# Products that nobody reads between the steps of a block inversion

**Profiler page.** The page is one execution under the profiler, slowest core; times in us unless marked ns, Lnnn a source line. Parts: engine busy times, 40 slices in busy tenths (PEclk is TensorE's granted clock), DMA queues, the critical chain, the costliest instruction groups (busy, mean ns, idle before and its releaser), DMA issues.

```text
span 1635.3 us, 23766 instructions
## 1 busy us (share of the span) xinstructions
PE 1576.9 (96%) x9226; PEld 1300.8 (80%) x9226; DVE 1276.9 (78%) x1072; ACT 953.1 (58%) x758; POOL 134.0 (8%) x87
## 2 busy tenths in 40 slices
PE   8979999999898899999999999999999999999996
PEld 6967589898686657888888888888888888888885
DVE  5954369543549657889889889889889889889888
ACT  6731244333113135768768768768768768777775
POOL 0010089000035110000000000000000000000000
PEclk9996999999999999999999999999999999999998
DMA  8102365556103065999999999999999999999993
GB/s 308 58 3 105 116 222 175 182 181 205 38 1 129 1 228 203 376 342 351 356 365 343 373 356 337 368 358 335 373 356 340 366 356 342 372 360 331 371 368 112
DMA packets 189639, 427.70 MB, mean 262 GB/s; under 512 B 6929, under 2 KB 49041, under 8 KB 175250
## 3 DMA queue, kind: packets, MB, share of 16 engines
q1 hardware_dynamic: 188722, 424.28, 72.5%
q0 software_dynamic: 576, 2.10, 0.4%
q10 hardware_dynamic: 288, 0.59, 0.1%
HBM read 425.89 MB, written 1.05 MB: 261 GB/s over the span
## 4 chain that ended last, share of the span: by engine, by line
PE 87%; DVE 9%; issue 2%; ACT 2%; DMA 0%; DVEq 0%; POOL 0%; ACTq 0%; POOLq 0%
PE ps L2017 38%; PE ps L2009 18%; PE ps L1280 7%; PE ps L1468 3%; PE ps L1268 3%; PE ps L455 3%; PE ps L1978 2%; PE ps L433 2%; PE ps L1994 2%; PE ps L574 2%; DVE split L1241 1%; DVE split L523 1%; DVE ring L1707 1%; PE ps L1496 1%; DVE ring L1790 1%
## 5 line engine op out<-in xcount | busy, mean ns | idle before, releaser
L1893 DVE TENSOR_TENSOR split<-ring,split 128x2048 fp32r<-128x2048 f32 x339 | 775.0, 2289 | 120.6 <-ACT split L1887 120.3
L1887 ACT ACTIVATE split<-ring 128x2048 fp32r<-128x2048 f32 x339 | 649.6, 1918 | 255.2 <-PE ps L2017 156.7
L2017 PE MATMUL ps<-split,xg_parts 128*128 128x512 f32 x2688 | 635.1, 392 | 1.4 <-DVE xg_parts L2174 0.6
L2017 PEld LDWEIGHTS ps<-split,xg_parts 128*128 128x128 f32 x2688 | 500.5, 188 | 106.8 <-issue 5.2
L2009 PE MATMUL ps<-split,ht_parts 128*128 128x512 f32 x1344 | 316.5, 391 | 0.0
L2009 PEld LDWEIGHTS ps<-split,ht_parts 128*128 128x128 f32 x1344 | 250.6, 188 | 51.1
L1241 DVE TENSOR_TENSOR split<-ring,split 128x2048 fp32r<-128x2048 f32 x33 | 95.1, 2887 | 64.6 <-ACT split L1236 64.6
L1236 ACT ACTIVATE split<-ring 128x2048 fp32r<-128x2048 f32 x33 | 63.2, 1915 | 115.3 <-PE ps L1280 75.8
L1280 PEld LDWEIGHTS ps<-xn_parts,split 128*128 128x128 f32 x1056 | 128.0, 192 | 1.2 <-DVE xn_parts L427 0.2
L1280 PE MATMUL ps<-xn_parts,split 128*128 128x256 f32 x1056 | 128.7, 283 | 0.0
L433 PE MATMUL ps<-consts 128*128 128x256 f32 (+1 forms) x212 | 74.5, 508 | 7.5 <-DMA vecs<-vecs_dram 7.5
(11 more groups left out here) (400 smaller groups left out, 1288.1 us busy)
## 6 DMA issues: line engine op xcount, KB each, us to landing
ring<-l_moe_w_gate_dram SPq DMA_DIRECT2D x114, 1024.0 KB, 5.2
ring<-l_moe_w_up_dram SPq DMA_DIRECT2D x113, 1024.0 KB, 5.4
ring<-l_moe_w_down_dram SPq DMA_DIRECT2D x112, 1024.0 KB, 5.5
ring<-l_w_in_dram SPq DMA_DIRECT2D x19, 1024.0 KB, 5.6
ring<-l_ffn_w_gate_dram SPq DMA_DIRECT2D x11, 1024.0 KB, 5.3
ring<-l_ffn_w_up_dram SPq DMA_DIRECT2D x11, 1024.0 KB, 5.2
ring<-l_ffn_w_down_dram SPq DMA_DIRECT2D x11, 1024.0 KB, 4.9
ring<-l_w_out_dram SPq DMA_DIRECT2D x4, 2048.0 KB, 11.3
```

Of the source, the lines that this page charges most:

```text
L1887: act.activation(split[:, n % 3, 0, :], raw, ACT.Copy).then_inc(hi_ready, 1)
L1893: dve.tensor_tensor(split[:, n % 3, 1, :], raw, split[:, n % 3, 0, :].bitcast(F32), ALU.subtract).then_inc(lo_ready, 1)
L2017: last = pe.matmul(ps[:, 2 + 2 * (u % 2) + (kind == "up"), :], xg_parts[:, a, 4 * half + j, :], w[:, b, j, :], start=half == j == a == b == 0,
```

**Old kernel.**

| | us |
|---|---|
| median of 3 runs | 1640.79 |
| lowest and highest run | 1637.59, 1641.04 |
| the profiled execution | 1637.14 |
| its span | 1635.3 |
| TensorE busy in it | 1576.9 (96%) |
| VectorE busy | 1276.9 (78%) |
| ScalarE busy | 953.1 (58%) |

**Reference program.**

```python
def rwkv7_step(state, inp):
    r_t, w_t, k_t, v_t, a_t, b_t = inp
    sa = jnp.einsum('bhvk,bhk->bhv', state, a_t)
    state = (state * w_t[:, :, None, :] + sa[..., None] * b_t[:, :, None, :]
             + v_t[..., None] * k_t[:, :, None, :])
    return state, jnp.einsum('bhvk,bhk->bhv', state, r_t)

def rwkv7_mix(p, mu, w0, w2, a0, a2, g2, k_k, k_a, r_k, ln_w, ln_b):
    ...
    s0 = jnp.zeros((bsz, A_HEADS, A_HEAD_DIM, A_HEAD_DIM), f32)
    _, y = lax.scan(rwkv7_step, s0, xs)
    ...

def even_layer(x, norm_pre_mix, w_in, rwkv_p, gmlp_p, w_out, norm_post_mix,
               norm_pre_ffn, ffn_p, norm_post_ffn):
    p = rms_norm(x, norm_pre_mix) @ w_in
    ya = rwkv7_mix(p[..., :A_IN], *rwkv_p)
    yb = gmlp_mix(p[..., A_IN:], *gmlp_p)
    y = jnp.concatenate([ya, yb], axis=-1) @ w_out
    x = x + rms_norm(y, norm_post_mix)
    ...
```

**Patch.** In `pe_mix0`, calls of `keep_busy` are added: one product of 256 columns (two from level 3 on) after each `more_mats` in levels 2 to 4, into bank 2 or bank 0; two after the last `more_mats`; three in place of two ahead of the 64x64 products; and in the first chunk two of 256 columns ahead of the wait for the copied right-hand side and two of 512 columns ahead of the wait for its solution, into bank 5. Nothing else is changed.

```diff
                 else:
                     more_mats(2 * lev - 3)
+                    keep_busy(pe, 2, 1 if lev < 3 else 2, T)
                 for g in range(2):
                     pe.wait_ge(v_ready, 2 * (lev - 1) + g + 1)
...
                     last.then_inc(t_done, 1)
                 more_mats(2 * lev - 2)
+                if lev > 1:
+                    keep_busy(pe, 0, 1 if lev < 3 else 2, T)
...
             more_mats(7)
+            keep_busy(pe, 2, 2, T)
             pe.wait_ge(mat_ready, 18)
...
-            keep_busy(pe, 0, 2, T)
+            keep_busy(pe, 0, 3, T)
             pe.wait_ge(mat_ready, 20)
...
+                if c == 0:
+                    keep_busy(pe, 5, 2, T)
                 pe.wait_ge(rhs_ready, c + 1)
                 for h in range(NH):
                     m = 2 * h + c
                     last = pe.matmul(ps[:, 1, h * HD:(h + 1) * HD], inv_full[:, m, :],
                                      rhs_tok[:, h * HD:(h + 1) * HD], start=True, stop=True)
                 last.then_inc(sa_done, 1)
+                if c == 0:
+                    keep_busy(pe, 5, 2)
                 pe.wait_ge(sa_ready, c + 1)
```

**After the run.** Change in run time: -0.37%.

The changed kernel takes 1634.37 us (median of 7 runs, 1633.49 to 1637.23), the kernel before beside it 1641.04 us (median of 7 runs, 1637.59 to 1644.37). The ratio is 0.9963 with a 95% interval of 0.9950 to 0.9977: faster by 0.37%, about 6 us. To read the traces one thing has to be known: executions of one and the same kernel differ by several us here, and the mean granted clock of TensorE differs with them. The first trace of the kernel before (1637.14 us) is of one of its fastest executions, that of the changed kernel (1637.23 us) of one of its slowest, so both spans read 1635 us and the gain has to be looked for stretch by stretch, and in further traces.

The account below looks back on a forecast made before the run. Between 100 and 155 us the chain of waits was taken to run almost wholly through TensorE, so its time there is the kernel's. Gains of 8.7 us less 3.1 paid, about 5.5 us, gave 1635.4 us, range 1629.5 to 1642.

Parts of the forecast that it names:

- 8.7 us less 3.1 us paid: Whole change: 8.7 us gained if the clock holds (6.7 and 2), 3.1 us paid for added products (1.5 and 1.6).
- The ten products in levels 2 to 4 were counted as free: Levels 2 to 4: at most four added records (1.0 us) per half level, about what the pauses hold, so no cost.
- the 1 us that was forecast for them: Behind level 4: the three added products find no pause and cost 1.5 us, at about 0.25 us a record, two records each.
- 2 us were to be gained in the second half of the levels: The 10.02 us ahead of the 18.25 us stretch, mostly 32x32 products bound by issue: 2 us less if the clock holds.
- 6.7 us were to be gained: The 18.25 us of work at a clock of 0.58 would take about 11.5 us if the clock holds: 6.7 us less.
- the place that the forecast had named as a risk: Around L735 to L748: the clock might drop once more, leaving 2 to 3 us of gain.
- 1.6 us were to be paid in the first chunk: First chunk: added products of 1.0 and 2.0 us stand in waits of about 0.69 us each, 1.6 us over.
- The second chunk was left out: Second chunk: the forecast has no term for it; its low-clock stretch was read until 151 us.
- Nothing downstream takes the gain back: Behind the stretch: nothing waits for a transfer, so the gain of about 5.5 us reaches the end.

**Why the prediction came true in its sum, and where its steps missed.**

**The main cause.** The change makes the kernel about 6 us faster because TensorE runs at its full clock (2.4 GHz) in more of the first mixer (the inversion in levels, the join to 64x64 blocks together with the first chunk of 128 tokens, and the second chunk), and it pays about 3 us, by an estimate, for that. The mean granted clock of an execution rose from 0.977 (median of 47 runs of the kernel before) to 0.985 (median of 7 runs). What that is worth can be read from the kernel before alone: its 47 runs reach from 1631.2 us at a clock of 0.984 to 1645.4 us at 0.972, and a line through them (correlation -0.89) stands at 1640.5 us for 0.977 and falls by 1.12 us for each 0.001. At 0.985 it gives 1631.5 us, 9.0 us less; the changed kernel took 1634.4 us, so 2.9 us are the price of the added products. Both are estimates: the clock is rounded to 0.001, which alone is 0.6 us, 0.985 lies just beyond the fastest of the 47 runs, and a line fitted the other way (the clock by the time) falls by 1.43 us for each 0.001. That the mere number of added instructions, or the pauses that they move, do not give the gain was shown with the same 17 products cut to 8 columns: the mean clock was 0.975 and the time 0.22% above the kernel before (0.10% to 0.35%), with the longest pause of level 4 in the same place as in the changed kernel (2.11 us).

The Trainium skill, page "TensorE: Matmul & The Clock Gate", section "What's actually happening", says of this clock that "the default state is throttled, and activity releases the throttle", and that the number of slow products at the start of one and the same kernel differs from run to run. The traces agree, here in the middle of a kernel: in three executions of the unchanged one, the second chunk took 15.17, 19.46 and 20.80 us.

**The gain was forecast as 8.7 us less 3.1 us paid, 1635.4 us.** Measured: 1634.4 us, and about 9.0 less 2.9 by the line above. The sum came true in part by luck, since several terms missed and made up for each other: four products counted as free cost about 2 us, and a stretch that the forecast left out gave about 3 us.

- *The ten products in levels 2 to 4 were counted as free, hidden in pauses of about a microsecond.* For the six in levels 2 and 3 this held in the main. From the larger products in the middle of level 2 to those in the middle of level 4, three traces of the kernel before took 14.55, 16.07 and 15.32 us and two of the changed one 15.50 and 14.67 us, with 3.4 us of added records in them (0.63, 0.63, 1.06 and 1.06). In the first trace of each, the pauses behind these records shrank from 5.32 us (1.28, 1.09, 1.33, 1.62) to 2.88 us (0.67, 1.01, 0.64, 0.56). The four products of level 4 were not free. From there to the join it took 9.55, 9.83 and 7.68 us before and 11.67 and 12.85 us after, 3.2 us more on the mean, of which the two products behind level 4 account for the 1 us that was forecast for them. In level 4 the added records did not fill the pause but stood behind it, at the low clock (2.0 us for two products).
- *2 us were to be gained in the second half of the levels, the clock holding there.* It did not hold: in both traces of the changed kernel it fell behind a pause of 1.83 us that had moved between the larger products of level 4 (mean clock 0.85 and 0.70 from 119.4 to 130.6 us, 0.51 before). It was back at the full level by 127.2 and 127.0 us. So the size was about right all the same: without the pauses and the added records, the stretch from the middle of level 4 to the join took 8.4 us in the trace that the forecast was read from and 5.7 and 6.9 us after.
- *From the 64x64 products to the first chunk's end 6.7 us were to be gained, about 5 us after what is paid there.* This one held: 26.4 us in the trace that the forecast was read from, 22.0 and 18.7 us after. Eight dense records there took 3.78 us before and 1.99 us after. In the second of the two traces, where the clock held throughout, the five groups of products of this stretch took 10.0 us in place of 16.3. (The forecast took 11.5 us for what 18.25 us at a clock of 0.58 scale to; the plain product is 10.6.) In the first the clock fell once more in the first chunk, just behind the place that the forecast had named as a risk. But this stretch does not set the change apart: it took 21.5 us with the added products cut to 8 columns too, in a kernel that is slower than before.
- *1.6 us were to be paid in the first chunk.* At the full clock it was less: the step that multiplies by the inverse took 3.64 us up to the next step, with the products of 512 columns behind it, and 2.59 us in the second chunk, without them, so 1.05 us over; the products of 256 columns cost 0.1 us (2.72 us up to that step, in place of 2.65 in a trace without them). At the low clock it is more: 6.35 us, where the kernel before took 4.36 us at that clock.
- *The second chunk was left out, so its gain was put at nothing.* The forecast read one trace (1637.1 us), in which the clock was full there. In two others of the unchanged kernel it was not, and the chunk took 4.3 and 5.6 us longer. In both traces of the changed kernel it took 15.17 us. On the mean of these few traces (three before, two after) the changed kernel pays 3.1 us in the levels (30.0 to 33.1), gains 4.9 us in the join and the first chunk (25.2 to 20.3) and 3.3 us in the second chunk (18.5 to 15.2): 5.1 us in all, of the 6 that the timing shows.
- *Nothing downstream takes the gain back.* True on the whole: the time outside the first mixer was 1565.4 to 1568.6 us in all eleven traces. Some 1.5 us of that spread is one dense stretch of the channel mixer behind a 3 us wait, where 24 records took 7.09 to 8.58 us.

**Which products do it.** The 13 in and behind the levels, without the four of the first chunk, give the whole gain: 1635.8 us, ratio 0.9965 (0.9947 to 0.9983). The four of the first chunk alone give none that can be measured, 0.9991 (0.9968 to 1.0014); in the one trace of that kernel they were paid at the low clock. The three behind level 4 alone give 0.15% (0.04% to 0.26%), the ten in the levels alone none that can be measured (0.9994, 0.9981 to 1.0008). So neither group of the 13 gives the full gain by itself, though the intervals are too wide to say that together they give more than the sum.

**Left open.** What decides whether the clock falls in the second chunk was not isolated, and it matters: the two traces of the changed kernel differ from that of the kernel with 8-column products mainly there (15.17 us against 20.74). It stayed up there in all three traces of kernels with wide products in the first chunk, and in one of eight without them. But five of the seven runs of the 13 products alone took 1634.6 to 1635.8 us, which leaves little room for a second chunk of 20 us (no execution of that kind was traced), so the first chunk's products cannot be said to be what keeps it up.

**What to carry to other kernels.**

Products that nobody reads can pay for themselves where the clock falls in a stretch of small products and waits: read their worth from one group of instructions that a trace shows at both levels, and count a product as free only where a trace of the changed kernel shows that the pause shrank: here six did hide in pauses, and four stood behind one that had moved. Fillers that start where the clock has already fallen cost twice (2.0 us in place of 1.06 for two products), and a part of them may buy little. Where executions of one kernel differ with the mean granted clock, one trace is one draw: set the clocks of the timed runs beside their times, and take two or three traces of the kernel before, before forecasting from one.

**What the runs showed of the hardware.**

The pauses that the profile puts down to "issue" (time in which it shows nothing that the engine waited for) inside the levels come by count, not by place. Timeline of the kernel before:

```profile
107.42 0.96 PE L681 MATMUL ps<-work_a 32*32 32x32 f32 x86 [1.28 <-issue]
108.32 0.49 PE L650 MATMUL ps<-xn,ring 64*128 64x128 f32 x4
108.64 0.60 PE L654 MATMUL ps<-xn,ring 64*128 64x256 f32 x4
109.17 0.47 PE L667 MATMUL ps<-work_a 32*32 32x32 f32 x33
110.73 1.03 PE L667 MATMUL ps<-work_a 32*32 32x32 f32 x95 [1.09 <-issue]
```

From one pause to the next there are 86 + 4 + 4 + 33 = 127 records, then 95 + 8 + 25 = 128, and so on to 120 + 8 = 128. In the changed kernel it is 124 + 4 = 128 at the pause ahead of L654: the added records shifted it from the small products to between the larger ones, where it was 1.83 us long in both traces. So a product placed where a pause stood also moves the pause. Why the pauses come every 128 records was not tried.

A second point: TensorE can be almost without a gap in the profile and still be granted half its clock. With the first chunk's four products alone it was busy for 19.63 of the 20.40 us from 130.6 to 151 us, and the granted clock in them was 0.50.
